# A two-block transformer kernel: the sums behind the norm after the MLP, and the projection of the memory's values, rebuilt

### Which function is being tuned?

```python
mem_n = rms_norm(mem, norm_mem)                      # 256 rows of memory
q, kv = rms_norm(x, norm_xattn) @ w_q, mem_n @ w_kv  # keys and values, 1024 wide each
x = x + softmax(q k^T / 16) v @ w_xo                 # 4 heads of 256
x = x + square(relu(rms_norm(x, norm_mlp) @ w_up)) @ w_down
x = rms_norm(x, norm_final)                          # end of the first block
ada = silu(c) @ w_ada + b_ada                        # shift, scale, gate: 1024 each
h = rms(x, g_pre) * (1 + scale) + shift              # head of the second block
proj = h @ w_in_2                                    # q, k, v and six more parts
```

### What does the change do?

The values of a head become a pair of panels of another layout: TensorE holds a tile of memory tokens as weights and moves 256 value columns past it, so each pair gives two tiles of tokens, and the first tile already needs half of the second panel. The eviction scales by a column (one value per token), and the turns and ScalarE's copies go. The two extra panels before the heads stand next to each other now. Behind the MLP the last tile's squares are no longer added by GpSimd: TensorE sums them straight into the same PSUM columns. The modulation's columns are made earlier, behind the first panel of `down3`, by 24 turns and six sums along the row. The first pair of panels takes the high operand of both panels ahead of the low one, and 12 products whose result is not used (`keep_busy`) are put between the norm's steps.

```diff
-         + [("q", 0), ("q", 1), ("kv", KT), ("q", 2), ("kv", KT + 1)]
-         + [("q", m) for m in range(3, KT)] + [("kv", m) for m in range(KT + 2, 2 * KT)])
+         + [("q", 0), ("q", 1), ("kv", KT), ("kv", KT + 1)]
+         + [("q", m) for m in range(2, KT)] + [("kv", m) for m in range(KT + 2, 2 * KT)])
...
-    def pair(self):
+    def pair(self, pair_step):
         self.begin(self.i)
         self.begin(self.i + 1)
         for k in range(KT):
-            self.step(self.i, k)
-            self.step(self.i + 1, k)
+            pair_step(self.i, k)
...
+        def value_step(i, k, t):
+            if t == 0 and k == KT // 2:
+                pe.wait_ge(lo_made, made(i + 1))
+            w, d = slot(i - t + k // (KT // 2)), k % (KT // 2)
+            hi, lo = (x[w][:, 2 * d:2 * d + 2, :].rearrange("p a n -> p (a n)") for x in (w_hi, w_lo))
+            o, tokens = bank[bank_of(i)][:, 0:2 * NP], slice(t * NP, (t + 1) * NP)
+            mm(o, memo[0][:, k, tokens], hi, k == 0, False)
+            mm(o, memo[1][:, k, tokens], hi, False, False)
+            ins = mm(o, memo[0][:, k, tokens], lo, False, k == KT - 1)
+            if t and (k + 1) % (KT // 2) == 0:
+                ins.then_inc(multiplied, 1)
...
+            if name == "kv" and m >= KT:
+                value_step(i, k, (m - KT) % 2)
+                return
...
-        def token_sums(sums, dst):
+        def token_sums(sums, dst, first):
             for q in range(S // NP):
-                ins = mm(dst[:, q:q + 1], sums[:, q * NP:(q + 1) * NP], mat("mean")[:, 0:1])
-            ins.then_inc(tok_mm, 1)
+                ins = mm(dst[:, q:q + 1], sums[:, q * NP:(q + 1) * NP], mat("mean")[:, 0:1], first and q == 0, not first)
+            return ins
...
-        mean(mem_sum, N_MEM)
+        mm(bank[7][:, 0:N_MEM], mat("mean"), mem_sum[:, :])
+        for t in range(2):
+            ins = mm(bank[7][:, N_MEM + t:N_MEM + t + 1], mem_sum[:, t * NP:(t + 1) * NP], mat("mean")[:, 0:1])
+        ins.then_inc(mean_done, 1)
...
-            for d in range(2):
-                evicted("kv", KT + 2 * h + d)
-                for mt in range(2):
-                    ins = turn(bank[6][:, (2 * mt + d) * NP:(2 * mt + d + 1) * NP],
-                               kvT[:, KT + 2 * h + d, mt * NP:(mt + 1) * NP])
-            ins.then_inc(vt_mm, 1)
...
-            pe.wait_ge(vt_done, h + 1)
+            for mt in range(2):
+                evicted("kv", KT + 2 * h + mt)
...
+        def keep_busy(count):
+            w = w_hi[slot(FIRST["qkv"])]
+            pe.wait_ge(lo_made, made(FIRST["qkv"]))
+            for _ in range(count):
+                mm(bank[4][:, :], w[:, 0, :], w[:, 0:4, :].rearrange("p k n -> p (k n)"))
+
+        p.to("down3")
+        p.steps(KT)
+        pe.wait_ge(ada_step, ADA_PARTS)
+        for c in range(3 * KT):
+            ins = turn(bank[2 + c // 4][:, c % 4 * NP:(c % 4 + 1) * NP], ada_sum[:, c * NP:(c + 1) * NP])
+            if c % 4 == 3:
+                ins.then_inc(ada_mm, 1)
         p.to("qkv")
 
-        def ada_columns(part):
-            for c in range(KT * part, KT * (part + 1)):
-                ins = mm(bank[2 + part][:, c:c + 1], ada_sum[:, c * NP:(c + 1) * NP], mat("mean")[:, 0:1])
-            ins.then_inc(ada_mm, 1)
-
-        pe.wait_ge(ada_step, ADA_PARTS)
-        ada_columns(1)
-        pe.wait_ge(summed, 3 * KT)
-        token_sums(acc, bank[7])
-        pe.wait_ge(summed2, KT)
-        token_sums(acc2, bank[6])
-        ada_columns(0)
+        pe.wait_ge(ada_cols, 7)
+        pe.wait_ge(summed, 3 * KT - 1)
+        token_sums(acc, bank[7], True)
+        pe.wait_ge(summed2, KT - 1)
+        token_sums(acc2, bank[6], True)
+        pe.wait_ge(squared, 5 * KT - 1)
+        last = (FIRST["qkv"] - 1) % 2
+        token_sums(sq[last], bank[7], False)
+        pe.wait_ge(squared, 5 * KT)
+        token_sums(tmp[last], bank[6], False).then_inc(tok_mm, 1)
+        keep_busy(6)
         token_spread(rstd, bank[5], 1)
-        ada_columns(2)
-        p.pair()
+        keep_busy(6)
+
+        def pair_step(i, k):
+            hi, lo = opA[0][:, k, :], opA[1][:, k, :]
+            pe.wait_ge(op_hi, OPERAND["x4"] + k + 1)
+            for n in range(2):
+                mm(bank[bank_of(i + n)][:, :], w_hi[slot(i + n)][:, k, :], hi, k == 0, False)
+                mm(bank[bank_of(i + n)][:, :], w_lo[slot(i + n)][:, k, :], hi, False, False)
+            pe.wait_ge(op_lo, OPERAND["x4"] + k + 1)
+            for n in range(2):
+                ins = mm(bank[bank_of(i + n)][:, :], w_hi[slot(i + n)][:, k, :], lo, False, k == KT - 1)
+                if k == KT - 1:
+                    ins.then_inc(multiplied, 1)
+
+        p.pair(pair_step)
...
-            ac.wait_ge(vt_mm, h + 1)
-            act(vtm[:, :, h * XD:(h + 1) * XD], bank[6][:, :].rearrange("p (m c) -> p m c", m=2), ACT.Copy).then_inc(vt_done, 1)
...
-            if name == "down3":
+            if name == "down3" and m < KT - 1:
...
-                tt(kvT[:, m, :], bank[j][:, 0:N_MEM], rstd_m[:, :], ALU.mult).then_inc(left[j], 1)
+                if m < KT:
+                    tt(kvT[:, m, :], bank[j][:, 0:N_MEM], rstd_m[:, 0:N_MEM], ALU.mult).then_inc(left[j], 1)
+                else:
+                    h, mt = divmod(m - KT, 2)
+                    ts(vtm[:, mt, h * XD:(h + 1) * XD], bank[j][:, 0:2 * NP], rstd_m[:, N_MEM + mt:N_MEM + mt + 1],
+                       ALU.mult).then_inc(left[j], 1)
...
+        p.to("down3")
+        p.steps(KT)
+        for b in range(6):
+            ve.wait_ge(ada_mm, b + 1)
+            ve.reduce_sum(adac[:, 4 * b:4 * b + 4], bank[2 + b][:, :].rearrange("p (c j) -> p c j", c=4), AX.X).then_inc(ada_cols, 1)
+        ve.wait_ge(ada_cols, 6)
+        tt(adac[:, :], adac[:, :], vecs[:, COL["b_ada"]:COL["b_ada"] + 24], ALU.add).then_inc(ada_cols, 1)
+        ve.wait_ge(ada_cols, 7)
+        stt(gain2, adac[:, 8:16], 1.0, vecs[:, COL["g_pre"]:COL["g_pre"] + 8], ALU.add, ALU.mult).then_inc(ada_cols, 1)
+        tt(gate2, adac[:, 16:24], vecs[:, COL["g_post"]:COL["g_post"] + 8], ALU.mult).then_inc(ada_cols, 1)
+        ve.wait_ge(ada_cols, 9)
+        tt(gain3, gain2, vecs[:, COL["norm_final"]:COL["norm_final"] + 8], ALU.mult).then_inc(ada_cols, 1)
...
-        def ada_columns(part, n):
-            c = slice(KT * part, KT * (part + 1))
-            ve.wait_ge(ada_mm, n)
-            stt(adac[:, c], bank[2 + part][:, c], float(D), vecs[:, COL["b_ada"] + KT * part:COL["b_ada"] + KT * (part + 1)],
-                ALU.mult, ALU.add).then_inc(ada_cols, 1)
-
-        ada_columns(1, 1)
-        ve.wait_ge(ada_cols, 1)
-        stt(gain2, adac[:, 8:16], 1.0, vecs[:, COL["g_pre"]:COL["g_pre"] + 8], ALU.add, ALU.mult).then_inc(ada_cols, 1)
-        ve.wait_ge(ada_cols, 2)
-        tt(gain3, gain2, vecs[:, COL["norm_final"]:COL["norm_final"] + 8], ALU.mult).then_inc(ada_cols, 1)
...
-        ve.wait_ge(tok_mm, 2)
+        ve.wait_ge(tok_mm, 1)
         ts(r1c, bank[7][:, 0:4], EPS, ALU.add).then_inc(tok_var, 1)
         ve.wait_ge(tok_var, 1)
         stt(rc, r1c, EPS, bank[6][:, 0:4], ALU.mult, ALU.add).then_inc(tok_var, 1)
         token_reciprocal(head_cols, 1)
         token_wide(rc, rstd)
-        ada_columns(0, 2)
         ve.wait_ge(tok_spread, 1)
-        ve.wait_ge(ada_cols, 4)
+        ve.wait_ge(ada_cols, 10)
...
+def for_tokens(w, n):
+
+    w = w.reshape(n // NP, KT * NP // n, NP, w.shape[1] // n, n)
+    return w.transpose(3, 0, 2, 1, 4).reshape(-1, NP, D)
```

More of the change, by code:

```diff
@@ L259, in build @@
     memo = [place(f"mem_{p}", [NP, KT, N_MEM], r_p + (8 + 4 * n) * TB, F32R) for n, p in enumerate(("hi", "lo"))]
-    kvT = place("kvT", [NP, 2 * KT, N_MEM], r_p + 16 * TB)
+    kvT = place("kvT", [NP, KT, N_MEM], r_p + 16 * TB)
     vtm = place("v_mem", [NP, 2, D], r_p)
     qT = place("qT", [NP, KT, S], r_p + 24 * TB)
-    rstd_m = place("rstd_mem", [NP, N_MEM], r_pad)
+    rstd_m = place("rstd_mem", [NP, N_MEM + 2], r_pad)
     mem_sum = place("mem_square_sum", [NP, N_MEM], r_pad + TB)
@@ L709, in tensor_program @@
                 ins.then_inc(turn_mm, 1)
-            if h:
-                pe.wait_ge(op_lo, OPERAND["xo"] + 2 * h)
-            for d in range(2):
-                evicted("kv", KT + 2 * h + d)
-                for mt in range(2):
-                    ins = turn(bank[6][:, (2 * mt + d) * NP:(2 * mt + d + 1) * NP],
-                               kvT[:, KT + 2 * h + d, mt * NP:(mt + 1) * NP])
-            ins.then_inc(vt_mm, 1)
             if h + 1 < XH:
@@ L721, in tensor_program @@
             pe.wait_ge(pt_a, h + 1)
-            pe.wait_ge(vt_done, h + 1)
+            for mt in range(2):
+                evicted("kv", KT + 2 * h + mt)
+            if h:
+                pe.wait_ge(op_lo, OPERAND["xo"] + 2 * h)
             for d in range(2):
@@ L779, in tensor_program @@
         pe.wait_ge(lora_in_s, 64 + 32)
-        pe.wait_ge(vt_done, 5)
+        pe.wait_ge(vt_done, 1)
         pe.wait_ge(cleared, CLEAR["kd"])
```

(15 more changed lines are left out.)

### What does the profiler show before the change?

The page is one execution under the profiler, slowest core; times in us unless marked ns, Lnnn a source line. Parts: engine busy times, 40 slices in busy tenths (PEclk is TensorE's granted clock), DMA queues, the critical chain, the costliest instruction groups (busy, mean ns, idle before and its releaser), DMA issues.

```text
span 1414.5 us, 20930 instructions
## 1 busy us (share of the span) xinstructions
PE 1396.2 (99%) x9006; PEld 1116.7 (79%) x9006; DVE 814.3 (58%) x1130; ACT 482.9 (34%) x731; POOL 139.3 (10%) x140
## 2 busy tenths in 40 slices
PE   7999999999999999999999999999999999999998
PEld 5687887878777888887788888887878877788886
DVE  7375654646558745354575674555435434768754
ACT  6332324234135343234431221313343332444323
POOL 1020302002002011001210000000140011003000
PEclk9999999999999999999999999999998999999999
DMA  5111201111042233222255543223221323212262
GB/s 190 58 46 32 77 30 61 46 46 61 32 164 95 99 131 123 90 75 75 89 182 194 190 164 104 89 97 97 97 90 60 98 97 108 85 60 75 78 174 90
DMA packets 42204, 136.18 MB, mean 96 GB/s; under 512 B 4649, under 2 KB 8361, under 8 KB 42112
## 3 DMA queue, kind: packets, MB, share of 16 engines
q1 hardware_dynamic: 33984, 114.57, 24.9%
q0 software_dynamic: 4080, 14.68, 2.7%
q10 hardware_dynamic: 4048, 5.59, 1.1%
HBM read 130.37 MB, written 2.10 MB: 94 GB/s over the span
## 4 chain that ended last, share of the span: by engine, by line
PE 81%; issue 15%; DVE 1%; POOL 1%; DMA 1%; ACT 1%; ACTq 0%; POOLq 0%; DVEq 0%
PE bank L414 79%; PE bank L417 2%; POOL acc L1223 1%; DMA xT<-x 1%; ACT scores L878 0%; DVE P L1377 0%; DMA w_raw<-panels 0%; DVE w_lo L1369 0%; DVE scores L1369 0%; ACT w_hi L878 0%; DVE x_tokens L1377 0%; DVE pad L1369 0%; DVE tmp L1369 0%; ACTq L881 0%; DVE opA_lo L1377 0%
## 5 line engine op out<-in xcount | busy, mean ns | idle before, releaser
L1369 DVE TENSOR_TENSOR w_lo<-w_raw,w_hi 128x1024 fp32r<-128x1024 f32 (+1 forms) x209 | 258.4, 1237 | 349.4 <-ACT w_hi L878 349.2
L414 PE MATMUL bank<-opA_hi,w_hi 128*128 128x512 f32 x1032 | 424.2, 411 | 9.6 <-DVE opA_lo L1377 7.9
L414 PE MATMUL bank<-opA_lo,w_hi 128*128 128x512 f32 x1032 | 409.2, 396 | 0.0
L414 PE MATMUL bank<-opA_hi,w_lo 128*128 128x512 f32 x1032 | 409.0, 396 | 0.0
L878 ACT ACTIVATE w_hi<-w_raw 128x1024 fp32r<-128x1024 f32 (+1 forms) x209 | 220.1, 1053 | 361.7 <-DMA w_raw<-panels 361.5
L414 PEld LDWEIGHTS bank<-opA_hi,w_hi 128*128 128x128 f32 x1032 | 194.7, 189 | 64.9 <-issue 15.5
L414 PEld LDWEIGHTS bank<-opA_hi,w_lo 128*128 128x128 f32 x1032 | 194.6, 189 | 47.3
L414 PEld LDWEIGHTS bank<-opA_lo,w_hi 128*128 128x128 f32 x1032 | 195.1, 189 | 43.1 <-issue 2.2
L414 PE MATMUL bank<-opB_hi,w_hi 128*128 128x512 f32 x448 | 178.6, 399 | 0.1
L414 PE MATMUL bank<-opB_hi,w_lo 128*128 128x512 f32 x448 | 177.2, 395 | 0.0
L414 PE MATMUL bank<-opB_lo,w_hi 128*128 128x512 f32 x448 | 177.2, 395 | 0.0
(11 more groups left out here) (305 smaller groups left out, 1572.9 us busy)
## 6 DMA issues: line engine op xcount, KB each, us to landing
w_raw<-panels SPq DMA_DIRECT2D x208, 512.0 KB, 3.3
ada_w<-ada POOLq DMA_DIRECT2D x24, 512.0 KB, 4.4
xT<-x ACTq DMA_DIRECT2D x1, 2048.0 KB, 14.4
x_tokens<-x_blocks SPq DMA_DIRECT2D x16, 128.0 KB, 3.8
out<-x_tokens SPq DMA_DIRECT2D x8, 256.0 KB, 2.0
memT<-mem ACTq DMA_DIRECT2D x1, 1024.0 KB, 5.6
xT<-x ACTq DMA_DIRECT2D x3, 256.0 KB, 7.6
xT<-x SPq DMA_DIRECT2D x3, 256.0 KB, 7.4
```

The lines of the kernel that those rows point to most:

```text
L414: return pe.matmul(o, lhsT, rhs, start=start, stop=stop, skip_group_check=True)
L1369: return ve.tensor_tensor(o, a, b, op)
```

### What were the times without the change?

| what | value |
|---|---|
| time, median of three | 1417.74 us |
| the profiled execution's own time, and its span | 1415.8 us, 1414.5 us |
| PE busy | 1396.2 us (99%) |
| DVE busy | 814.3 us (58%) |
| ACT busy | 482.9 us (34%) |
| POOL busy | 139.3 us (10%) |
| granted clock of PE, mean | 0.996 |
| low half of a weight panel on DVE (`w_lo`) | 1237 ns each |
| addition of squares on POOL (`acc<-acc,sq`, 24 of them) | 1361 ns each |

### Faster or slower?

The edit hardly moved the run time (-0.34%).

The changed kernel takes 1412.05 us (median of six runs, 1411.79 to 1414.10) against 1417.35 us for the kernel before (1417.03 to 1418.84): a ratio of 0.9966, 95% interval 0.9955 to 0.9977. It is 5.3 us faster. I had forecast 1415.4 us, 2.3 us less than the 1417.74 us then known, with a range down to 1413.2 us.

The account below looks back on a forecast made before the run. PE is busy for 99% of the span, so its work and the two places where it waits or runs slowly count. Terms: -3.7 + 2.6 + 0.3 - 1.9 + 0.4 = -2.3 us, giving 1415.4 us, range 1413.2 to 1417.0.

Parts of the forecast that it names:

- the size of the gain behind the MLP: In the norm behind the MLP: the third panel starts near 1075.5 to 1078 us, 2.5 to 5 us gained, 3.7 likely.
- VectorE sets the pace of the new pair: First pair behind the MLP: from its first scaled tile VectorE, not PE, sets the pace, about 14 to 14.5 us.
- The earlier sums: Norm behind the MLP: without GpSimd's last addition the final sums end about 1.1 us earlier.
- the 24 turns: PE work put into a stretch where PE never waits: 0.109 us each, 2.6 us lost.
- the gain in the heads: In the heads four groups of four turns and the wait for the last value copy go: 1.9 us gained.
- the memory's columns: Added PE work for the memory's two columns: some 0.3 us lost.
- the query panel behind the two value panels: Adjacent value panels free their slot half a panel later: 0.4 us of waiting before the next query panel.
- The way to the other side: Half-clock useless products delay spread and pair, value panels wait in every head: about 1419.5 us; chance of slower 0.07.

### Why was the prediction too small?

The main cause of the 5.3 us is the norm behind the MLP. With that half of the change alone the kernel took 1414.15 us against 1417.16 us, with the values' half alone 1416.45 us, where the interval reaches past zero. The norm gains in two ways, a shorter chain and less time at half clock, and the second pays mainly on top of the first. On the old chain, with the modulation's columns moved away, the 12 products that keep TensorE occupied brought the kernel from 1417.55 to 1416.83 us, within the noise. With the sums shortened and the high operand taken first, beside the same 12 products, it took 1414.15 us. The whole change takes 1414.37 us without the 12 products, and 1412.05 and 1412.40 us with them in two series of runs. The halves alone add up to 3.7 us by the medians; the rest lies within the intervals and is not explained.

- **The step that failed: the size of the gain behind the MLP, put at 2.5 to 5 us, 3.7 as the likely figure.** Between the two profiled executions it is 3.55 us (25.30 to 21.75 us from the last tile's addition to the third panel), but both executions stand apart from the medians, 1.55 us under the one and 1.85 us over the other. The measured 5.3 us ask for some 6.75 us there, an estimate from the traces' other terms: 24 turns that cost 2.62 us, heads that are 1.84 us shorter, and 0.67 us lost ahead of them.
- **1.55 us of the miss lie in the base.** It was one execution of the kernel before, 1415.8 us, in which the clock stood at half from about 1060.4 to 1070.7 us. An execution with the same old norm and a mean clock of 0.994 had it at half from 1056 to 1073 us and took 27.94 us for the stretch. Of 46 recorded executions of the kernel before 23 stood at 0.994, 21 at 0.995 and two at 0.996.
- **The other 1.85 us lie in the changed kernel.** Its profiled execution, at 0.997, is one of its two longest; four of six, at 0.998 to 1.0, took 1411.79 to 1412.12 us. None of these left a trace, but the norm's half alone did at 0.998, with 20.85 us for the stretch. From 27.94 us to the 20.85 to 21.75 us of the new norm the gain is 6.2 to 7.1 us, and with the other terms the sum is -4.7 to -5.6 us, which brackets the 5.3 us. The 27.94 us belong to the lower clock of the kernel before, so this is an estimate from single executions.
- **The clue was on the table.** The profiled execution was 1.2 us shorter than the shortest of the three timed ones (1415.8 against 1417.03 us). I subtracted a gain read from the first from the median of the second. The Trainium skill (TensorE: Matmul & The Clock Gate, Part 1: The HAM clock gate) says that the number of products at the low clock differs from run to run of one kernel. The traces agree for the old norm, which two traced kernels share: the fall began 5.1 us behind the last tile's addition in one (1055.28 to about 1060.4 us) and 2.3 us behind it in the other (1053.74 to about 1056.1 us).
- **I forecast that VectorE sets the pace of the new pair, and it does.** Its first scaled tile came 7.5 us behind the last tile's addition, where the forecast amounts to 6.0 to 7.6 us. From there to the end of its eviction (1064.03 to 1078.14 us) it took 14.1 us, where 14 to 14.5 us were forecast, and the eviction (1077.45 us) follows its low panel (1076.13 us, 1.22 us long) without a wait for TensorE. In the kernel before TensorE set the pace there, partly at half clock, and VectorE waited 1.64 us for it before the eviction: with the old norm 6.8 us more at half clock went with 2.64 us more in the stretch (25.30 to 27.94 us). Without the 12 products VectorE waits 1.40 us for TensorE before that eviction.
- **The earlier sums were sized well.** I forecast them 1.1 us earlier; VectorE takes them up 4.07 us after TensorE's first work behind the last panel (1056.34 to 1060.41 us) against 5.26 us before (1055.08 to 1060.34 us), 1.19 us earlier.
- **The costs and the heads came as forecast:** the 24 turns 2.6 forecast, 2.62 us measured; the gain in the heads 1.9 against 1.84 us; the memory's columns and the query panel behind the two value panels 0.3 + 0.4 against 0.67 us together. In time the values' half alone gave -0.7 us, with an interval of about -2.1 to +0.3 us (0.9985 to 1.0002 of 1417 us), against -1.17 us in the traces.
- **The way to the other side, that the useless products at half clock hold up the spread and that value panels wait for their second half, is half true.** The products end at 1062.94 us where the column was ready at 1061.71 us, 1.2 us of delay in an execution with the clock down. In that execution the higher clock in the pair did not quite pay for it: the stretch took 21.75 us, and 21.53 us without the products at the same mean clock. By the medians of all timed executions the products pay, 1412.05 against 1414.37 us. Between 400 and 660 us TensorE waited for a low part only once, 0.3 us, at the query panel.

What stays open: how the 2.7 us between 1416.83 and 1414.15 us split between the shorter sums and the high operand first, which were not run apart; how long the stretch is in the changed kernel's executions at 0.998 to 1.0, of which no trace was kept; why the clock falls earlier in some executions; and what else sets executions of one kernel apart, as the changed kernel took 1413.9 and 1413.18 us at the same mean clock of 0.997 with stretches of 21.75 and 21.77 us.

### What carries over to other kernels?

Before a gain is read from one profile, hold its time and its granted clock against the timed runs: where the profiled execution is shorter than all of them, as here, its waits can be the mild ones. In a chain of small steps between two dense stretches, shorten the chain and fill the waits with dense products together; here, on the old chain, the filler brought the clock up and the time hardly down, and the short chain without filler left some 2 us on the table. Once the clock is up, look for who sets the pace next: here it is VectorE, which still ends the pair with a low panel and an eviction.

### What did the runs show of the hardware?

The clock fell to half while TensorE was listed as busy throughout, with products of one column: in the changed kernel's profiled execution it had nothing else between 1056.34 and 1060.23 us, and the granted clock is 0.82 for 1058.0 to 1060.2 us and 0.50 behind it. It rose again while 512-column products ran, at about 1066 us in the changed kernel, where the 12 products began at 1060.23 us, and at about 1071 us with the columns moved alone, where the pair began at 1068.20 us. Executions of the kernel before lie up to 3.65 us apart (1415.22 to 1418.87 us), with medians of 1417.80 us at a mean clock of 0.994 and 1416.99 us at 0.995. The changed kernel's two executions at 1.0 are its shortest, 1411.79 and 1411.87 us, though one at 0.998 took 1411.88 us.
